# Running sums of a state-space layer: broadcast through DRAM instead of broadcast by matmul

## The edit

One matmul now makes the running sums of both tiles as rows, one row per tile and head. ScalarE copies the 16 rows out of PSUM, the sync engine stores them to a DRAM tensor, waits for the store, and loads the first tile's 8 rows into all partitions of `decay`; the second tile's 8 rows are loaded after the first tile's last use of `decay`. VectorE subtracts in place. On VectorE the first tile's `take_logits` comes before its `decay_argument`, and on ScalarE `exp_logits(0)` before `exp_decay(0)`. The load of `out0` is issued after the store and the first broadcast.

```diff
--- before.py
+++ after.py
@@ -52,7 +52,7 @@
 def psum_jobs():
 
     both = range(TILES)
-    sums = [[("cum_col", t), ("cum_row", t, 0), ("cum_row", t, 1)] for t in both]
+    sums = [[("cum_col", 0), ("cum_rows",)], [("cum_col", 1)]]
     idx_dots = [[("idx_dot", t, g) for g in range(4)] for t in both]
     logits = [[("logits", t, n) for n in range(4)] for t in both]
     probs = [[("T_p", t, n) for n in range(2 * (t + 1))] for t in both]
@@ -147,6 +147,7 @@
         at = SCRATCH + 2048 + CT * RAW_LEN
         decay = view(arena, at, SSD_HEADS, P)
         turns = view(arena, at, 2 * TILES * HALF_FREQS)
+        cum_rows = view(arena, at + 1024, P)
         idx_nat = view(arena, at + 640, TILES, 3 * P)
         xdt = view(arena, at + 1536, SSD_HEADS, 64)
         xdt_end = view(arena, at + 2048, SSD_HEADS, 64)
@@ -248,6 +249,8 @@
         idx_t_ready, qk_t_ready, rel_ready, rel_used = (sem(n) for n in ("idx_t_ready", "qk_t_ready", "rel_ready", "rel_used"))
         z_ready, raw_ready, conv_ready, silu_ready, v_ready = (sem(n) for n in ("z_ready", "raw_ready", "conv_ready", "silu_ready", "v_ready"))
         decay_arg_ready, decay_ready, decay_masked = (sem(n) for n in ("decay_arg_ready", "decay_ready", "decay_masked"))
+        cum_rows_ready, cum_stored, cum_rows_in = (sem(n) for n in ("cum_rows_ready", "cum_stored", "cum_rows_in"))
+        cum_store = nc.dram_tensor("cum_store", (TILES * SSD_HEADS, P), f32, kind="Internal").ap()
         logits_ready, probs_ready, probs_t_ready = (sem(n) for n in ("logits_ready", "probs_ready", "probs_t_ready"))
         xs_ready, b_nat_ready, xdt_ready, state_ready = (sem(n) for n in ("xs_ready", "b_nat_ready", "xdt_ready", "state_ready"))
         attn_ready, attn_t_ready = sem("attn_ready"), sem("attn_t_ready")
@@ -391,12 +394,22 @@
             sp.dma_start(x_sb, x.rearrange("(t p) n -> p t n", p=P)).then_inc(x_in, 16)
             for place, source in ((norm_w[:, :], ssm_norm_w), (ln_gb[:, 0, :], ln1_g), (ln_gb[:, 1, :], ln1_b)):
                 sp.dma_start(place, cast_rows(source)).then_inc(ln1_in, 16)
+            def spread_cum_rows(t):
+                mine = cum_store[t * SSD_HEADS:(t + 1) * SSD_HEADS, :]
+                sp.dma_start(decay, mine.partition_broadcast(P)).then_inc(cum_rows_in, 16)
+
             wait_job(sp, ("proj_k", 1))
+            sp.wait_ge(cum_rows_ready, 1)
+            sp.dma_start(cum_store[:, :], cum_rows[0:TILES * SSD_HEADS, :]).then_inc(cum_stored, 16)
+            sp.wait_ge(cum_stored, 16)
+            spread_cum_rows(0)
             load_chunk("out0", w_out_rows, 0)
 
             wait_job(sp, ("idx_dot", 1, 3))
             sp.wait_ge(rel_used, TILES)
             load_head(0)
+            wait_job(sp, ("y_diag", 0))
+            spread_cum_rows(1)
 
             wait_job(sp, ("logits", 1, 3))
             load_head(1)
@@ -542,14 +555,10 @@
                 wait_bank(pe, job)
                 mm(bank(job)[:, 0:SSD_HEADS], lhsT=upper[:, :], rhs=dta[:, t * SSD_HEADS:(t + 1) * SSD_HEADS],
                    start=True, stop=True).then_inc(full(job), 1)
-                for half in range(2):
-                    job = ("cum_row", t, half)
+                if t == 0:
+                    job = ("cum_rows",)
                     wait_bank(pe, job)
-                    for n in range(4):
-                        col = t * SSD_HEADS + 4 * half + n
-                        last = mm(bank(job)[:, n * P:(n + 1) * P], lhsT=dta[:, col:col + 1].broadcast_to([P, P]),
-                                  rhs=upper[:, :], start=True, stop=True)
-                    last.then_inc(full(job), 1)
+                    mm(bank(job)[0:TILES * SSD_HEADS, 0:P], lhsT=dta[:, :], rhs=upper[:, :], start=True, stop=True).then_inc(full(job), 1)
 
             def logits_of(t, some=range(4)):
                 pe.wait_ge(qk_t_ready, 2 * t + 2)
@@ -950,6 +959,13 @@
                 act.wait_ge(free(job), use(job))
                 act.sem_inc(v_ready, 1)
 
+            def take_cum_rows():
+                job = ("cum_rows",)
+                wait_job(act, job)
+                run(cum_rows[0:TILES * SSD_HEADS, :], bank(job)[0:TILES * SSD_HEADS, 0:P], ACT.Copy).then_inc(free(job), 1)
+                act.wait_ge(free(job), use(job))
+                act.sem_inc(cum_rows_ready, 1)
+
             def exp_decay(t):
                 act.wait_ge(decay_arg_ready, t + 1)
                 if t == 0:
@@ -1088,8 +1104,9 @@
             take_qk(0, 0)
             take_qk(1, 0)
             take_index_dots(1)
+            take_cum_rows()
+            exp_logits(0)
             exp_decay(0)
-            exp_logits(0)
             act.wait_ge(keys_in, 3 * 16)
             act.wait_ge(scratch_roped, 1)
             take_xbc(0, 0)
@@ -1327,20 +1344,13 @@
                 wait_job(dve, job)
                 link(copy(cum[:, mine], bank(job)[:, 0:SSD_HEADS]))
                 dve.sem_inc(free(job), 1)
-                if t:
-                    wait_job(dve, ("y_diag", t - 1))
-                for half in range(2):
-                    job = ("cum_row", t, half)
-                    wait_job(dve, job)
-                    if t == 0:
-                        link(tt(to_end[:, 4 * half:4 * half + 4], bank(job)[:, P - 1:4 * P:P], cum[:, 4 * half:4 * half + 4], ALU.subtract))
-                    for n in range(4):
-                        h = 4 * half + n
-                        ins = ts(decay[:, h, :], bank(job)[:, n * P:(n + 1) * P], cum[:, t * SSD_HEADS + h:t * SSD_HEADS + h + 1],
-                                 0.0, ALU.subtract, ALU.min)
-                    ins.then_inc(free(job), 1)
-                    dve.wait_ge(free(job), use(job))
-                dve.sem_inc(decay_arg_ready, 1)
+                dve.wait_ge(cum_rows_in, 16 * (t + 1))
+                if t == 0:
+                    link(tt(to_end[:, :], decay[:, :, P - 1], cum[:, 0:SSD_HEADS], ALU.subtract))
+                for h in range(SSD_HEADS):
+                    ins = ts(decay[:, h, :], decay[:, h, :], cum[:, t * SSD_HEADS + h:t * SSD_HEADS + h + 1],
+                             0.0, ALU.subtract, ALU.min)
+                ins.then_inc(decay_arg_ready, 1)
 
             def take_logits(t):
                 nk = (t + 1) * P
@@ -1480,8 +1490,8 @@
             select_keys(0, range(2, TOPK_KEYS // 8))
             dve.sem_inc(scratch_roped, 1)
             link(nc.vector.memset(xbc_raw[:, :, 0:CONV_WIDTH - 1], 0.0))
+            take_logits(0)
             decay_argument(0)
-            take_logits(0)
             sum_scores(1)
             convolve(0, 0)
             select_keys(1, range(0, 3))
```

## The computation

```
def segsum(a):
    t = a.shape[-1]
    ac = jnp.cumsum(a, axis=-1)
    seg = ac[..., :, None] - ac[..., None, :]
    mask = jnp.tril(jnp.ones((t, t), dtype=bool))
    return jnp.where(mask, seg, -jnp.inf)
...
    ac = (dt * a).reshape(bsz, nc, CHUNK, nh).transpose(0, 3, 1, 2)
    a_cum = jnp.cumsum(ac, axis=-1)
    decay_in = jnp.exp(segsum(ac))
    cb = jnp.einsum('bclhn,bcshn->bhcls', cc, bc)
    y_diag = jnp.einsum('bhcls,bcshp->bclhp', cb * decay_in, xc)
    decay_to_end = jnp.exp(a_cum[..., -1:] - a_cum).transpose(0, 2, 3, 1)
```

## The kernel as it stood

| | before |
|---|---|
| time, median of 3 runs | 797.49 us (796.72 to 799.77) |
| profiled execution, time | 797.22 us |
| profiled execution, span | 795.5 us |
| PE busy | 561.3 us (71%) |
| DVE busy | 546.2 us (69%) |
| ACT busy | 454.4 us (57%) |
| POOL busy | 280.7 us (35%) |
| DMA, chain that ended last | 54% of the span |
| gathers' queue, share of 16 engines | 81.5% |

### Profiler output for the unedited kernel

The page is one execution under the profiler, slowest core; times in us unless marked ns, Lnnn a source line. Parts: engine busy times, 40 slices in busy tenths (PEclk is TensorE's granted clock), DMA queues, the critical chain, the costliest instruction groups (busy, mean ns, idle before and its releaser), DMA issues.

```text
span 795.5 us, 10181 instructions
## 1 busy us (share of the span) xinstructions
PE 561.3 (71%) x3356; PEld 463.7 (58%) x3356; DVE 546.2 (69%) x1393; ACT 454.4 (57%) x815; POOL 280.7 (35%) x269
## 2 busy tenths in 40 slices
PE   7999999999868788566545556646555555465595
PEld 4476488776867787465545455645454545454542
DVE  1688469899654857676767577866667676767545
ACT  0225127868754576757665666756565656565533
POOL 0000004427423345444444444433434435344410
PEclk9999999999979989767877777676767777767899
DMA  7993018999999999999999999999999999999993
GB/s 241 390 393 119 0 54 298 388 423 421 420 420 420 421 421 421 421 421 422 420 422 421 421 421 422 420 422 421 421 421 422 422 422 422 422 422 422 422 421 147
DMA packets 50706, 300.04 MB, mean 377 GB/s; under 512 B 5733, under 2 KB 8037, under 8 KB 16873
## 3 DMA queue, kind: packets, MB, share of 16 engines
q0 software_dynamic: 37152, 268.45, 81.5%
q1 hardware_dynamic: 11112, 29.63, 9.9%
q10 hardware_dynamic: 2400, 1.44, 0.6%
HBM read 298.45 MB, written 1.05 MB: 377 GB/s over the span
## 4 chain that ended last, share of the span: by engine, by line
DMA 54%; PE 19%; DVE 15%; issue 5%; ACT 3%; POOL 2%; SPq 0%; DVEq 0%; POOLq 0%; ACTq 0%
DMA arena<-in_expert_uv,expert 53%; PE bank L507 6%; PE bank L678 4%; PE bank L622 3%; DVE arena L1608 2%; PE bank L519 2%; DMA ln_gb<-in_w_q 2%; POOL arena L467 2%; PE bank L641 1%; ACT arena L1055 1%; PE bank L707 1%; DVE big L1318 1%; DVE score L1593 1%; DVE picked L1594 1%; ACT weight L1045 1%
## 5 line engine op out<-in xcount | busy, mean ns | idle before, releaser
L678 PE MATMUL bank<-ident,arena 128*128 128x128 f32 x1920 | 305.4, 330 | 217.1 <-ACT arena L1055 215.7
L467 POOL DMA_INDIRECT arena<-in_expert_uv,expert x254 | 275.3, 1084 | 477.9 <-PE bank L678 256.5
L1608 DVE SCALAR_TENSOR_TENSOR arena<-x_sb,arena 128x1024 f32<-128x1024 f32 x256 | 307.8, 1224 | 172.4 <-DMA arena<-in_expert_uv,expert 164.6
L678 PEld LDWEIGHTS bank<-ident,arena 128*128 128x128 f32 x1920 | 283.0, 175 | 242.5 <-ACT arena L1055 235.3
L1055 ACT ACTIVATE arena<-arena,weight 128x1024 f32<-128x1024 f32 x240 | 257.0, 1138 | 2.2
L1040 ACT ACTIVATE gelu<-dots 128x4 f32<-128x4 f32 (+2 forms) x80 | 16.3, 204 | 223.1 <-DVE arena L1608 218.5
L1045 ACT ACTIVATE weight<-gelu,gate 128x1 f32<-128x1 f32 x256 | 56.5, 285 | 3.6
L507 PE MATMUL bank<-arena,x_t 128*128 128x512 f32 (+1 forms) x128 | 54.0, 574 | 4.5 <-DMA x_t<-in_x_columns 3.8
L507 PEld LDWEIGHTS bank<-arena,x_t 128*128 128x128 f32 x128 | 24.7, 201 | 27.5 <-issue 24.1
L707 PE MATMUL bank<-arena,mid 128*128 128x512 f32 x64 | 29.1, 600 | 2.3 <-ACT mid L1052 2.2
L641 PE MATMUL bank<-x_t,arena 128*128 128x128 f32 x256 | 29.9, 275 | 0.0
(11 more groups left out here) (237 smaller groups left out, 502.9 us busy)
## 6 DMA issues: line engine op xcount, KB each, us to landing
arena<-in_w_in SPq DMA_DIRECT2D x5, 2048.0 KB, 18.8
arena<-in_w_out SPq DMA_DIRECT2D x2, 2048.0 KB, 19.3
arena<-in_peer_wq SPq DMA_DIRECT2D x4, 1024.0 KB, 9.2
arena<-in_expert_uv,expert POOLq DMA_INDIRECT x254
mix<-in_peer_wq SPq DMA_DIRECT2D x2, 1024.0 KB, 4.9
big<-in_peer_wq SPq DMA_DIRECT2D x2, 1024.0 KB, 4.9
x_sb<-in_w_q SPq DMA_DIRECT2D x1, 1024.0 KB, 10.3
ln_gb<-in_w_q SPq DMA_DIRECT2D x1, 1024.0 KB, 12.4
```

Of the source, the lines that this page charges most:

```text
L467: pool.indirect_dma_start(out=arena[:, slot * SLOT:(slot + 1) * SLOT], out_offset=None, in_=expert_uv, in_offset=bass.IndirectOffsetOnAxis ...
L678: last = mm(banks[2 * tile + k // 4][:, (k % 4) * P:(k % 4 + 1) * P], lhsT=arena[:, at + k * P:at + (k + 1) * P], rhs=ident[:, :], is_tran ...
L1608: ins = stt(rows, x_rows[:, bass.ds(tile * D_MODEL, D_MODEL)], 1.0, rows, ALU.mult, ALU.mult, accum_out=dots[:, parity, j:j + 1])
```

## Measured

The kernel now needs 0.98% more time.

| | before | after |
|---|---|---|
| median | 797.11 us (796.21 to 799.77, 4 runs) | 805.36 us (804.22 to 807.23, 4 runs) |
| profiled execution | 797.22 us, span 795.5 us | 807.23 us, span 805.5 us |

The ratio is 1.0098, with a 95% interval of 1.008 to 1.0117: the change makes the kernel slower by 8.25 us at the median. The profiled execution of after is the slowest of its four, so the two traces differ by 10.0 us.

A forecast was written before the change was run, and what follows sets the result against it. The prediction took the expert gathers, started by the first tile, to bound the kernel. The first convolution's 6.1 us of delay, less 0.3 us gained from the second tile's matmuls, gave 803.3 us, range 799 to 807.

The forecast's parts named there:

- What bounds the kernel: From 200 to 700 us the expert gathers fill the DMA engines at 421 GB/s; time lost by the first tile is not won back.
- The round trip: Sync engine's queue: store lands at about 60.3 us behind the last bias row, broadcast takes 3.6, sums there at 63.9.
- the strongest way to the other side: Store and broadcast slip past the queued loads, landing by 56 us; earlier logits and lighter TensorE win 1 to 3 us: 795.5.
- The delay of the convolution: VectorE, after late sums, subtractions (2.6 us) and index scores (4.1), reaches the first convolution at about 70.7 instead of 64.63 us.
- the convolution, the SiLU and the matmuls behind it as one chain that only shifts: From first convolution to first gather: one chain, carrying the 6.1 us of delay.
- The matmuls removed: TensorE: 2.05 us of matmuls removed for each tile; of the second tile's, 0.3 us counted as a gain.
- the strongest counter-argument: Transfers landing by 56 us, with earlier logits and lighter TensorE, win 1 to 3 us, for 795.5 us.

## Afterwards

### Why the prediction was right, and which step of it missed

**The main cause.** The kernel is slower because the running sums arrive at 63.7 us where VectorE wants them at 56, with the first convolution behind them in program order, so that the first tile's chain to the first expert gather is late. With the same round trip, its sums arriving just as late, but the convolution taken ahead of their use, the kernel took 796.97 us against 797.54 for the kernel before, and with the sums used first it took 805.36 against 797.11. About half of the loss is the wait itself; the rest is TensorE's clock, which fell from 1.00 to 0.50 while TensorE stood idle for 7.20 us. With 30 otherwise useless matmuls in that idle time the changed kernel took 801.95 us, which is 3.9 us over the kernel before instead of 8.25.

**What bounds the kernel: right.** It was said that a delay of the first tile is not won back, since the expert gathers fill the DMA engines. From the first gather to the end it is 675.1 us before and 675.4 after, and between 674.9 and 676.4 in all six variants.

**The round trip: right, by the size too.** The store was predicted to land at about 60.3 us and the sums at 63.9, as they stand behind the loads on the same queue. The 8 KB store took 9.2 us, to 59.2 us, 0.2 us after the load ahead of it, and VectorE went on at 63.66 us. (The 4.9 us for 1024 KB, from which the broadcast's time was estimated, was taken for an empty queue; the load ahead landed last only at 65.0 us, 1.5 us after the issue at 63.50. A load of that size issued after the last landing took 4.8 us in the changed kernel, so nothing hangs on it.) With the store and the broadcast on ScalarE's own queue the store took 4.5 us, but the broadcast 7.0 instead of the 3.5 us it takes in idle DMA engines, and the sums still came at 61.8 us (803.65 us in all). With the 2048 KB weight load, which went out ahead of the broadcast there, held back until the broadcast had landed, they came at 60.0 us (802.35 us). So the strongest way to the other side, transfers that pass the loads and land by 56 us, was not reached with a queue of its own either.

**The delay of the convolution: right, over by 1.1 us.** Predicted 6.1 us, measured 4.97 from trace to trace. The subtractions were taken at 2.6 us with the small operations before them, as they had cost when they read from PSUM; from SBUF the eight of them took 1.66 us, and VectorE was through after 1.9. The sums came 0.2 us earlier than forecast, and rounding is the rest. ScalarE's exponential and its copy of the projection did fit under the index scores, as was said: VectorE went from the scores to the convolution without a wait.

**The step that missed: the convolution, the SiLU and the matmuls behind it as one chain that only shifts.** It carried 6.1 us of delay to the end, less 0.3, and so gave 803.3 us. The chain did not only shift. TensorE was through with its other work 2.0 us earlier (at 72.96 us instead of 74.96; 1.66 us of that is the rows' matmuls, 0.39 us instead of 2.05, the rest was there before them), and the SiLU that it waits for came 5 us later, so it stood idle for 7.20 us instead of 0.23. Its granted clock fell to 0.50, and the matmuls from `cb`, the first behind the SiLU, to the next group of the `proj_z` projection took 11.19 us instead of 6.37: 4.82 us that the sum had no term for. The Trainium skill tells of this case (TensorE: Matmul & The Clock Gate, HAM oscillation: a wait for data between matmuls can let the gate throttle, and the next matmuls then run at half clock); the trace agrees, with a mean of 0.55 in 76 to 80 us, during the wait, and 0.50 until after 88 us.

**The number: in part luck.** 803.3 less 1.1, plus 4.8, plus the 0.3 that was not gained gives 807.3 us, and the profiled execution of the changed kernel took 807.23, above the upper bound of 807. The median of 805.36 us lay within the range, but the range was not made for a fallen clock, and it held because one step was too high and the other executions were faster than the profiled one.

**The matmuls removed: no gain, as nearly said.** 0.3 us was counted for the second tile; the gathers' 675 us show none of it. For the first tile 2.05 us were said to be removed, but 0.39 us stayed for the new rows, and the 1.66 us on TensorE only lengthened the wait at `cb`. The new order alone, with all matmuls kept, took 796.68 us, ratio 0.9992 (0.9979 to 1.0006): the earlier logits gave nothing certain either, as TensorE was busy until `cb` in any case. The 1 to 3 us that the strongest counter-argument hoped to win are not seen even where the late sums cost nothing (796.97 us against 797.54, with the convolution ahead of their use); sums that land by 56 us were not run.

**What stays open.** In the medians the 30 matmuls give back 3.4 us, or 4.3 when each kernel is set against its own runs of the kernel before; in the profiled spans 4.8. How much the price of the fallen clock varies from run to run was not measured, since only one execution of each kernel has a trace. Why the broadcast on ScalarE's queue still took 6.0 us with that 2048 KB load out of its way is not shown.

### What to carry to other kernels

A small transfer's price is what is queued ahead of it and what else the DMA engines move, not its size: 8 KB took 9.2 us here, and a queue of its own removed only half of that. Such a round trip was free here (796.97 us against 797.54) where its result was used late enough, so place its consumer behind all that doesn't need it, before moving the transfer. And where a change makes TensorE wait for several microseconds, price the matmuls behind the wait at the clock they will get, and look there first when a loss is twice the delay.

### What the runs showed of the hardware

- Idle stretches of TensorE of 3.95, 4.99 and 7.20 us, after full work at a clock of 1.00, were each followed by a granted clock of 0.50; 0.18, 0.23 and 1.28 us were not. After the one of 3.95 us the first matmuls still ran at full clock (0.71 us for four records), and the clock was at 0.50 from 80 to 84. It came back late: in the changed kernel matmuls ran again from 80.16 us, and it was still 0.50 in the whole stretch from 84 to 88 and 0.74 in 88 to 92; where they ran again from 78.36 and 76.56 us it was 0.72 and 0.96 in 84 to 88.
- What the fallen clock cost from `cb` to `proj_z` was 3.3, 3.8 and 4.8 us after 3.95, 4.99 and 7.20 us of idleness.
- 512 KB broadcast from 4 KB of DRAM to all partitions took 3.5 us in idle DMA engines. On a queue of its own it took 7.0 us while the other queue kept the engines full to the end, and 6.0 us where they were full only until about 58 us of its 54.0 to 60.0. An 8 KB store took 4.5 us on its own queue, with 9.2 us behind the loads, and in the last microsecond before that landing the engines were almost idle (a share of 0.04 from 58.2 to 59.16 us).
- Eight subtractions of 128x128 float32 took 1.66 us from SBUF in place, and 2 x 1.13 us when they read from PSUM.
